# Turning cached keys before, not after, the scores and values of a step in a two-layer decoder trunk

**Trace summary.** One profiled execution on the slowest core, in us unless ns is written; L12 is line 12 of the kernel. 1 busy time (PEld: TensorE's weight loads), 2 busy tenths in 40 slices (PEclk: granted clock), 3 DMA queues, 4 the chain that ended last, 5 costly groups with the idle time before them and its releaser, 6 DMA issues. The chain is left out here.

```text
span 3209.0 us, 50554 instructions
## 1 busy us (share of the span) xinstructions
PE 2998.4 (93%) x19894; PEld 2866.9 (89%) x19894; DVE 1403.1 (44%) x1823; ACT 905.4 (28%) x1229; POOL 889.4 (28%) x415
## 2 busy tenths in 40 slices
PE   6979987998999999999999899899899999999994
PEld 6978876888999999999989788789899999999994
DVE  5145445554434334333461444655443343343435
ACT  3035554443212111112230444443321121111111
POOL 2113222332222222222211334355312222222220
PEclk8989997999999999999999899999999999999997
DMA  2112211221111111111111333233111111111111
GB/s 99 54 50 68 66 40 50 81 82 53 40 40 52 53 52 39 39 39 53 54 33 47 88 98 87 59 104 107 61 40 40 40 52 53 52 39 39 40 40 53
DMA packets 177557, 182.75 MB, mean 57 GB/s; under 512 B 31927, under 2 KB 167569, under 8 KB 177334
## 3 DMA queue, kind: packets, MB, share of 16 engines
q1 hardware_dynamic: 175086, 172.14, 17.6%
q10 hardware_dynamic: 2304, 8.39, 0.8%
HBM read 171.67 MB, written 8.99 MB: 56 GB/s over the span
## 5 line engine op out<-in xcount | busy, mean ns | idle before, releaser
L334 PE MATMUL psum<-x_hi,w_hi 128*128 128x344 f32 x2688 | 578.5, 324 | 4.2 <-issue 2.7
L334 PE MATMUL psum<-x_lo,w_hi 128*128 128x344 f32 x2688 | 572.0, 321 | 0.0
L334 PE MATMUL psum<-x_hi,w_lo 128*128 128x344 f32 x2688 | 569.5, 320 | 0.0
L334 PEld LDWEIGHTS psum<-x_hi,w_hi 128*128 128x128 f32 x2688 | 451.9, 189 | 7.2 <-issue 4.5
L334 PEld LDWEIGHTS psum<-x_lo,w_hi 128*128 128x128 f32 x2688 | 456.3, 190 | 0.0
L334 PEld LDWEIGHTS psum<-x_hi,w_lo 128*128 128x128 f32 x2688 | 450.1, 189 | 0.0
L867 DVE TENSOR_TENSOR xT<-psum,xT 128x1032 f32<-128x1032 f32 x176 | 217.0, 1233 | 287.1 <-PE psum L334 287.1
L1266 PE MATMUL psum<-wt,tokv 128*64 128x128 f32 x2304 | 321.1, 287 | 0.0
L713 POOL TENSOR_TENSOR w_lo<-raw,w_hi 128x2048 fp32r<-128x2048 f32 x44 | 203.3, 4621 | 421.1 <-ACT w_hi L709 421.1
L1670 POOL TENSOR_SCALAR rows<-rows,stat 128x128 f32<-128x128 f32 (+7 forms) x128 | 220.4, 1726 | 320.2 <-DVE stat L1419 320.1
L854 POOL TENSOR_TENSOR act_lo<-gate,act_hi 128x1032 fp32r<-128x1032 f32 x44 | 106.2, 2413 | 716.0 <-ACT act_hi L825 716.0
(11 more groups left out here) (202 smaller groups left out, 4379.5 us busy)
## 6 DMA issues: line engine op xcount, KB each, us to landing
kpage<-in_cache_k_dram SPq DMA_DIRECT2D x256, 128.0 KB, 2.0
vpage<-in_cache_v_dram SPq DMA_DIRECT2D x256, 128.0 KB, 2.0
raw<-in_ffn_w_a_dram SPq DMA_DIRECT2D x22, 1024.0 KB
raw<-in_ffn_w_b_dram SPq DMA_DIRECT2D x22, 1024.0 KB
raw<-in_ffn_w_down_dram SPq DMA_DIRECT2D x22, 1024.0 KB
raw<-in_w_qkv_dram SPq DMA_DIRECT2D x10, 1024.0 KB, 4.8
ncum<-ncum_scratch ACTq DMA_DIRECT2D x16, 512.0 KB, 3.9
raw<-in_w_o_dram SPq DMA_DIRECT2D x6, 1024.0 KB, 5.0
```

The lines of the kernel that those rows point to most:

```text
L334: last = nc.tensor.matmul(out[:, c, 0:NG], w[:, k, cols], r(k)[:, c * NG:(c + 1) * NG], start=(k == 0 and part == 0), stop=(k == kt - 1 an ...
```

**Timings so far.**

- median of 3 runs: 3211.01 us (3208.99 to 3216.0)
- the profiled execution: 3211.01 us, span 3209.0 us
- TensorE matmul busy: 2998.4 us (93%)
- VectorE busy: 1403.1 us (44%)
- ScalarE busy: 905.4 us (28%)
- GpSimd busy: 889.4 us (28%)

**Computes.**

```python
# D_MODEL 1024, SEQ 1024, DEPTH 2, DEC_BATCH 8, PAST_LEN 2048, PAGE_SIZE 128
# N_HEADS 16, N_KV_HEADS 4, HEAD_DIM 64, D_FF 2816
for i in range(DEPTH):
    h = rms_norm(x, norm_mix[i])
    q, k, v = split_qkv(h @ w_qkv[i], B, T)
    k_all = extend_with_past(k, cache_k[i], page_table)   # pages only for the sample group
    v_all = extend_with_past(v, cache_v[i], page_table)
    if i == 0:    # stick-breaking
        z = q @ k_all.T * scale
        log_keep = where(past, log_sigmoid(-z), 0)
        w = where(past, exp(log_sigmoid(z) + reverse_cumsum(log_keep) - log_keep), 0)
    else:         # forgetting
        w = softmax(where(visible, q @ k_all.T * scale + decay, -inf))
    x = x + (w @ v_all) @ w_o[i]
    h = rms_norm(x, norm_ffn[i])
    y, conv_rows = conv_ffn(h, prev, ...)
    x = x + y
return rms_norm(x, norm_final), ...   # and the new keys, values, decays, conv rows
```

**Modification.** In TensorE's loop the keys are turned right behind the weights of the same step, ahead of the scores and values; in ScalarE's loop their copy goes ahead of `mid(N + ahead)`, which is the nonlinearity of a later step. The numbering of groups, banks and semaphores is unchanged.

```diff
@@ TensorE's loop over the steps
                     for N in range(STEPS + 1):
                         if N < STEPS:
                             turn(N)
+                            for u in units_at(k_step, N):
+                                turn_keys(u)
                         if N + 3 < STEPS:
                             scores(N + 3)
                         if N >= 1:
                             values(N - 1)
-                        for u in units_at(k_step, N):
-                            turn_keys(u)
-                        for u in units_at(k_step, N - 1):
-                            score_keys(u)
+                            for u in units_at(k_step, N - 1):
+                                score_keys(u)
                         for u in units_at(v_step, N):
                             sum_values(u)
@@ ScalarE's loop over the steps
                     for N in range(STEPS):
                         copy_turned(N)
+                        for u in units_at(k_step, N):
+                            copy_keys(u)
                         if N + ahead < STEPS:
                             mid(N + ahead)
-                        for u in units_at(k_step, N):
-                            copy_keys(u)
                         if heads_prepared_at(N) is not None:
                             prepare(heads_prepared_at(N))
```

**After the run.** Run time went up by 2.7%.

The changed kernel took 3300.06 us (median of 4 runs, 3295.78 to 3304.81) against 3213.51 us before (also 4 runs, one more than above): a ratio of 1.0271, 95% interval 1.025 to 1.0292, or 87 us slower. The forecast was 3247 us.

The account below looks back on a forecast made before the run. TensorE was taken to set the pace in the 58 steps of each layer's prompt attention with cached keys. New waits of 52 us less about 16 us gave +36 us, 3247 us, between 3216 and 3282.

Parts of the forecast that it names:

- The wait for the bank: Key transposes in two-bank steps, both layers: 58 waits of about 0.9 us for the first group's bank, 52 us.
- What comes back: Waits already there, above all the weights' for VectorE's copy (11.9 us in layer 0), shrink: about 16 us off, both layers.
- The step that failed: TensorE in the cached-key steps: nothing removed, four transposes per page pair only moved; the sum holds waits, no slower work.
- The second step that failed: ScalarE's keys' copy ahead of the next nonlinearity: now earlier, it no longer holds the next bank; no cost counted.
- The way to a faster kernel: VectorE and ScalarE set the pace: all 52 us fall into existing waits, 17.5 us go; about 3195 us, chance 0.09 faster.

**Why the prediction was wrong.**

**The cause of the 87 us.** In half of the steps the weights take both transpose banks. There TensorE now asks for a bank before the copy that frees it is done, stands, and runs part of the work behind those waits at its lower clock; ScalarE's changed order makes the copies later still. The waits of the key transposes rose from 12.0 to 64.7 us, of which 13.4 us came back at the weights' transposes; all in all TensorE was idle 41.5 us more and busy 45.8 us more (3044.2 against 2998.4) with the same instructions. With TensorE's order changed alone the kernel took 3275.92 us. With it changed only in steps whose weights take both banks it took 3264.45 us, and only in steps that leave a bank free 3214.04 us, as before.

**The wait for the bank: right in its place, and near in its sum.** The prediction had 58 waits of 0.9 us in the steps whose weights take both banks, 52 us; measured were 52.7 us more. But the sum agrees in part by luck. TensorE's order alone raised the key waits to 53.8 us, 41.8 more. The rest came with ScalarE's order, which the prediction took to cost nothing.

**What comes back: nearly right.** The prediction took off 16 us for waits that shrink, the weights' waits for VectorE's copy above all; 13.4 us came back, and of that 11.3 us there (17.2 to 5.9 us). Waits alone would have given about the +36 us of the forecast: TensorE's idle time grew by 41.5 us.

**The step that failed: TensorE's work was taken to last as long as before.** The sum had waits only. The busy time grew by 45.8 us, more than the idle time, and most of that is the clock. In the changed kernel, windows of 2 us around one step of layer 0 that turns two units of keys (us, busy of PE, PEld, DVE, ACT, POOL, granted clock, DMA):

```profile
360.00:362.00 2.00, 0.55 (x5) 0.31 (x3) 1.31 (x2) 1.95 (x3) 0.00 (x0) 1.00 0.00 0
362.00:364.00 2.00, 0.54 (x3) 0.55 (x4) 1.97 (x2) 1.38 (x2) 0.00 (x0) 0.86 0.00 0
364.00:366.00 2.00, 0.57 (x3) 0.17 (x1) 1.97 (x2) 0.60 (x1) 0.00 (x0) 0.50 0.00 0
366.00:368.00 2.00, 1.07 (x5) 1.07 (x6) 0.88 (x2) 0.00 (x0) 1.16 (x1) 0.50 0.48 130
368.00:370.00 2.00, 2.00 (x11) 1.88 (x10) 0.00 (x0) 0.00 (x0) 0.84 (x1) 0.50 0.12 36
370.00:372.00 2.00, 1.59 (x12) 1.11 (x10) 1.11 (x2) 0.54 (x2) 0.00 (x0) 0.93 0.34 105
```

and TensorE's key transposes in and behind it (the last number is the wait ahead of them):

```profile
363.46 1.12 PE L1276 MATMUL psum<-ident,kpage 128*128 128x128 f32 x4 [2.91 <-ACT wt L1609]
...
366.93 1.12 PE L1276 MATMUL psum<-ident,kpage 128*128 128x128 f32 x4 [2.36 <-DVE wt L1428]
...
372.11 0.66 PE L1276 MATMUL psum<-ident,kpage 128*128 128x128 f32 x4 [0.53 <-ACT kt L1617]
```

Two waits of 2.91 and 2.36 us stand close together; the granted clock falls from 1.00 to 0.50 (from 2.4 to 1.2 GHz), and four transposes take 1.12 us where they take 0.66 us once it is back. Over the two stretches in which keys are turned, one in each layer, the clock fell from 0.93 to 0.87 and from 0.96 to 0.93. At two levels, 1.00 and 0.50, this is about 121 us at the lower level (0.13 x 2 x 315.4 and 0.07 x 2 x 277.3) against 57 us before (0.07 x 2 x 263.3 and 0.04 x 2 x 244.7). Half of the 64 us more, some 32 us, is an estimate of what the slower work cost.

About 14 us of the added busy time are left, and most of that is on the key scores, which the change put behind the values instead of behind the key transposes. Eight of them in a row, before and after at full clock, and their sum before, after, and with 406 transposes added to the changed kernel:

```profile
308.48 0.96 PE L1292 MATMUL psum<-qd,kt 128*128 128x8 f32 x8
313.30 1.06 PE L1292 MATMUL psum<-qd,kt 128*128 128x8 f32 x8
L1292 PE MATMUL psum<-qd,kt 128*128 128x8 f32 x1024 | 123.9, 249 | 0.2
L1292 PE MATMUL psum<-qd,kt 128*128 128x8 f32 x1024 | 143.7, 269 | 0.0
L1293 PE MATMUL psum<-qd,kt 128*128 128x8 f32 x1024 | 136.0, 261 | 0.0
```

In the last of the three the clock is back, and the key scores still take 12.1 us more than before. Why they take longer in the new place is not shown. How much of it the kernel's time shows is open: with the keys turned early only in steps that leave a bank free they took 131.7 us, and the kernel took no longer than before.

That the waits lower the clock was tested with those 406 needless transposes, put in the place of idle time: the changed kernel became 32 us faster, 3268.46 us, with the clock back at 0.94 and 0.98 in the two stretches. The added work took 40.8 us, the key waits fell by 35.1 us, and the rest of TensorE's work took some 36 us less. The reckoning by two levels gives an estimated 37 us for it (46 us at the lower level, 0.06 x 2 x 296.0 and 0.02 x 2 x 265.9, against 121 us). The Trainium skill, "TensorE: Matmul & The Clock Gate", section "A second HAM failure mode: psum-queue depth-cycling", says of another kernel that short idle times between groups of matmuls that cycle through PSUM banks made TensorE's clock swing. The trace agrees: with 67 waits of 1.0 us in the mean (64.7 us) before the key transposes, the granted clock of layer 0's stretch went from 0.93 to 0.87.

**The second step that failed: that ScalarE has room for a copy ahead of its nonlinearity.** The prediction counted the earlier key copy on ScalarE as a gain only and gave its order no cost, without a reason. ScalarE is busy for 28% of the span, but it works in program order. With its order changed alone the kernel took 3289.41 us: the key copy waited 149.3 us for the keys in layer 0's stretch (33.4 us before), and the nonlinearity, VectorE's scan and VectorE's copy of the weights waited behind it. In the changed kernel the keys come early, so that it costs less, about 24 us (3300.06 us against 3275.92 us with TensorE's order alone). It shows where a step with two units has left both `kt` buffers, into which the keys are copied, full. There ScalarE stood 3.84 us at the key copy, and a step for which the prediction had read a wait of 0.7 us off the trace before waited 2.59 us.

**The range.** The upper end, 3282 us, allowed for 71 us, double the forecast, and still had no term for the clock. The 3275.92 us of TensorE's order alone lie under it, so it took ScalarE's order as well to pass it. The way to a faster kernel that the prediction named, that all new waits fall into waits that are there already, did not come about: of those only 13.4 us went away.

**What to carry to other kernels.**

Before a step is moved ahead in a loop, ask which buffer it needs and which copy frees it, and read from the trace when that copy ends; where it ends after the new place, as in a two-bank step here, other work has to stand between, and where the buffer was free here the move was harmless but gained nothing. A wait on TensorE has a second price: read the granted clock of the stretch, and where it is already under 1.00, add a term for slower work, which here was some 32 us beside 41.5 us more of idle time. An engine that is mostly idle can still hold the chain, since whatever stands first in its program order holds all behind it.

**What the runs showed of the hardware.**

Added work can make a kernel faster: 406 more transposes, 40.8 us of work, took 32 us off the changed kernel. And the times of one kernel spread with its granted clock: with the keys turned early only in steps that leave a bank free, ten runs went from 3204.02 us at a mean clock of 0.966 to 3229.34 us at 0.959, a spread of 0.8%, as large as some of the effects measured here. By two levels, 1.00 and 0.50, the 0.007 between them is an estimated 22 us of slower work, most of the 25 us.
